# A hybrid decoder layer in fp32: the hidden-tile exchange moved from GpSimd's DMA queue to SyncE's, and three VectorE steps reordered

## What was changed

The sixteen exchange DMAs of each superblock are issued by SyncE instead of GpSimd: in a fast superblock behind its eight weight loads, in the others behind the seventh. In the fast superblocks the transpose into `squared` moves from behind piece 11 to behind piece 13 on VectorE, and the first two weight sums move from behind the split of piece 1 to ahead of the split of piece 0. GpSimd keeps only the pooling windows.

```diff
--- before.py
+++ after.py
@@ -86,7 +86,7 @@
 FAST_FREE = (-6, -4, -2, 0, 5, 9, 12, 12)
 COPY_P1_AT, ROUND_FAST_AT = 8, 17
 FOLD_AT = (15, 16, 17)
-MERGE_AT, PRODUCT_AT, SQUARE_H_AT, SPLIT_FAST_AT = 2, 4, 11, 18
+MERGE_AT, PRODUCT_AT, SQUARE_H_AT, SPLIT_FAST_AT = 2, 4, 13, 18
 
 
 U0, W0 = 48, 64
@@ -378,10 +378,22 @@
                           3 * AW + g * GROUP_COLS:3 * AW + (g + 1) * GROUP_COLS]
                      .rearrange("(t p) n -> p t n", p=P), MID_FIRST, c)
 
+            def exchange(n, dst):
+
+                sp.wait_ge(h_squared, n + 1)
+                for q in range(SB):
+                    for c in range(SB):
+                        for_half = dst[c * SQ:(c + 1) * SQ, :, :, :].rearrange(
+                            "p (t q) k j -> p t q (k j)", q=SB)[:, :, q, :]
+                        sp.dma_start(for_half, squared[q * SQ:(q + 1) * SQ, c, :, :]
+                                     .rearrange("p (t k) j -> p t (k j)", k=SB)).then_inc(h_turned, 16)
+
             def load_gate_up(f, i):
                 first, fi = gate_first(f, i), f["sb"] + i
                 for c in range(8):
                     load_wide(f["gate"] if c < 4 else f["up"], c % 4, i * QCOLS, first, c)
+                    if c == EXCHANGE_AT:
+                        exchange(fi - 1, turned)
 
             def load_fast(f, i, shift):
 
@@ -447,6 +460,8 @@
                         sp.dma_start(out_gain[:, :], norm_final.rearrange("(o d) -> o d", o=1)
                                      .broadcast_to((P, D))).then_inc(out_gain_landed, 16)
                     load_wide(f["down"], c % (FT // 4), c // (FT // 4) * QCOLS, first, c)
+                    if c == EXCHANGE_AT:
+                        exchange(f["sb"] + GATE_SBS - 1, last_turned)
 
             for f in ffns:
                 if f["turn"] == 0:
@@ -1458,11 +1473,10 @@
 
                 turn, first, fi = f["turn"] + 2 * i, fast_first(f, i), f["sb"] + i
                 nth = f["fast"] + i - 1
+                add_sum(nth, T1, turn, shift)
+                add_sum(nth, T3, turn, shift)
                 for p in range(FAST_PIECES):
                     split_fast(first, p, shift)
-                    if p == B11_1:
-                        add_sum(nth, T1, turn, shift)
-                        add_sum(nth, T3, turn, shift)
                     if p == B22:
                         add_sum(nth, T2, turn, shift)
                     if p == T2 - 1:
@@ -1795,23 +1809,8 @@
                     step(pool.tensor_scalar(cur, cur, 1.0 / WINDOWS[g], None, ALU.mult))
                     pool.tensor_tensor(own, cur, own, ALU.subtract).then_inc(pooled_hi_groups, 1)
 
-            def exchange(n, dst):
-
-                pool.wait_ge(h_squared, n + 1)
-                for q in range(SB):
-                    for c in range(SB):
-                        for_half = dst[c * SQ:(c + 1) * SQ, :, :, :].rearrange(
-                            "p (t q) k j -> p t q (k j)", q=SB)[:, :, q, :]
-                        pool.dma_start(for_half, squared[q * SQ:(q + 1) * SQ, c, :, :]
-                                     .rearrange("p (t k) j -> p t (k j)", k=SB)).then_inc(h_turned, 16)
-
-            for f in ffns:
-                for i in range(1, GATE_SBS):
-                    exchange(f["sb"] + i - 1, turned)
-                exchange(f["sb"] + GATE_SBS - 1, last_turned)
-                if f["turn"] == 0:
-                    pool.wait_ge(qk_ready, 4)
-                    far_windows()
+            pool.wait_ge(qk_ready, 4)
+            far_windows()
 
 
 TRIG_STEPS = 11
```

## The program it belongs to

```python
def swiglu(h, w_gate, w_up, w_down):
    return (jax.nn.silu(h @ w_gate) * (h @ w_up)) @ w_down

def reference(x, ...):
    x = x + 0.5 * swiglu(rmsnorm(x, norm_ffn1), w1_gate, w1_up, w1_down)
    h = rmsnorm(x, norm_mix); q, k, v, u = split(h @ w_in)
    x = x + concat(moba_attention(q, k, v), multiscale_pool(u, ...)) @ w_out
    x = x + 0.5 * swiglu(rmsnorm(x, norm_ffn2), w2_gate, w2_up, w2_down)
    return rmsnorm(x, norm_final)
```

## Baseline

| what | value |
|---|---|
| time, median of 3 (lowest to highest) | 1721.32 us (1721.05 to 1721.49) |
| the profiled execution: time, span | 1721.32 us, 1719.5 us |
| TensorE busy, granted clock | 1706.5 us (99%), 0.999 |
| VectorE, ScalarE, GpSimd busy | 1226.1, 845.6, 204.8 us |
| SyncE's queue (`q1`), share of 16 DMA engines | 332.51 MB, 58.7% |
| GpSimd's queue (`q0`), share of 16 DMA engines | 11.56 MB, 2.4% |
| exchange DMAs: count, size, median from issue to landing | 320, 32.0 KB, 5.6 us |
| gate loads: count, size, median from issue to landing | 84, 1024.0 KB, 5.3 us |
| output stores on SyncE's queue, landing min/median/max | 2.0/2.4/2.7 us |
| ScalarE waiting for the exchange: total, times | 84.6 us, 16 |

### Profiler output for the unedited kernel

How to read it: one execution, slowest core, us unless ns; L and a number is a source line. 1 busy time by engine, 2 the same in 40 slices (tenths; PEclk the granted TensorE clock), 3 DMA queues, 4 the chain that set the end, 5 groups by cost and what they waited for, 6 DMA issues and landing times.

```text
span 1719.5 us, 20848 instructions
## 1 busy us (share of the span) xinstructions
PE 1706.5 (99%) x7638; PEld 1414.8 (82%) x7638; DVE 1226.1 (71%) x1417; ACT 845.6 (49%) x989; POOL 204.8 (12%) x376
## 2 busy tenths in 40 slices
PE   9999999999999999999999999999999999999998
PEld 7788888888888888888888888888887888888886
DVE  7988888886555566587877888888888865554554
ACT  6555555554444444454554555555555554443443
POOL 0111111111110000000040001111111111100000
PEclk9999999999999999999999999999999999999999
DMA  8666666666665555665544565666666666655552
GB/s 293 190 215 216 213 214 217 213 209 209 207 208 196 196 195 191 209 202 192 170 153 164 196 196 179 216 214 214 213 217 197 216 220 203 232 190 193 193 195 98
DMA packets 186226, 346.28 MB, mean 201 GB/s; under 512 B 11768, under 2 KB 23984, under 8 KB 186032
## 3 DMA queue, kind: packets, MB, share of 16 engines
q1 hardware_dynamic: 172960, 332.51, 58.7%
q0 software_dynamic: 11264, 11.56, 2.4%
q10 hardware_dynamic: 1936, 1.32, 0.3%
HBM read 331.71 MB, written 2.10 MB: 194 GB/s over the span
## 4 chain that ended last, share of the span: by engine, by line
PE 96%; DVE 1%; issue 1%; ACT 1%; DMA 1%; POOL 0%; ACTq 0%; SPq 0%; DVEq 0%
PE banks L508 28%; PE banks L509 27%; PE banks L510 27%; PE banks L611 3%; PE banks L612 3%; PE banks L610 3%; PE banks L494 2%; PE banks L527 1%; PE banks L497 1%; POOL turned L1805 0%; DMA turned<-squared 0%; PE banks L704 0%; DVE w_lo L1412 0%; PE banks L728 0%; DVE w_lo L1181 0%
## 5 line engine op out<-in xcount | busy, mean ns | idle before, releaser
L1181 DVE TENSOR_TENSOR w_lo<-raw,w_hi 128x1024 fp32r<-128x1024 f32 x366 | 449.7, 1232 | 349.9 <-ACT w_hi L852 348.4
L852 ACT ACTIVATE w_hi<-raw 128x1024 fp32r<-128x1024 f32 x366 | 386.6, 1060 | 513.4 <-PE banks L510 487.6
L508 PE MATMUL banks<-w_hi,act 128*128 128x512 f32 x1280 | 499.1, 390 | 3.2 <-DVE w_lo L1412 3.2
L510 PE MATMUL banks<-w_lo,act 128*128 128x512 f32 x1280 | 498.0, 389 | 0.0
L509 PE MATMUL banks<-w_hi,act 128*128 128x512 f32 x1280 | 498.0, 389 | 0.0
L1412 DVE TENSOR_TENSOR w_lo<-raw,w_hi 128x1024 fp32r<-128x1024 f32 (+1 forms) x288 | 328.7, 1159 | 111.4 <-ACT w_hi L991 109.0
L991 ACT ACTIVATE w_hi<-raw 128x1024 fp32r<-128x1024 f32 (+1 forms) x288 | 286.9, 1010 | 223.7 <-PE banks L510 200.5
L508 PE MATMUL banks<-w_hi,h 128*128 128x512 f32 x832 | 323.8, 389 | 0.0
L510 PE MATMUL banks<-w_lo,h 128*128 128x512 f32 x832 | 323.7, 389 | 0.0
L509 PE MATMUL banks<-w_hi,h 128*128 128x512 f32 x832 | 323.7, 389 | 0.0
L508 PEld LDWEIGHTS banks<-w_hi,act 128*128 128x128 f32 x1280 | 240.3, 188 | 54.5 <-DVE w_lo L1412 4.4
(11 more groups left out here) (173 smaller groups left out, 1194.3 us busy)
## 6 DMA issues: line engine op xcount, KB each, us to landing
raw<-in_w_down SPq DMA_DIRECT2D x88, 1024.0 KB, 5.0
raw<-in_w_gate SPq DMA_DIRECT2D x84, 1024.0 KB, 5.3
raw<-in_w_up SPq DMA_DIRECT2D x84, 1024.0 KB, 5.5
raw<-in_w_in SPq DMA_DIRECT2D x32, 1024.0 KB, 5.2
raw<-in_w_out SPq DMA_DIRECT2D x16, 1024.0 KB, 5.0
turned<-squared POOLq DMA_DIRECT2D x320, 32.0 KB, 5.6
raw<-in_w_up SPq DMA_DIRECT2D x8, 512.0 KB, 9.2
raw<-in_w_gate SPq DMA_DIRECT2D x7, 512.0 KB, 9.5
```

The costliest lines, as they stand in the source:

```text
L508: pe.matmul(dst, operand[:, k, hi], w_hi[:, s, w], start=k == first, stop=False)
L510: mm = pe.matmul(dst, operand[:, k, hi], w_lo[:, s, w], start=False, stop=k == last)
L852: act_e.activation(w_hi[:, s, :], raw[:, (p // 2) % RAW_SLOTS, off:off + PIECE], ACT.Copy).then_inc(hi_ready, 1)
L1181: dve.tensor_tensor(w_lo[:, s, :], raw[:, (p // 2) % RAW_SLOTS, off:off + PIECE], w_hi[:, s, :].bitcast(F32), ALU.subtract).then_inc(lo_re ...
```

## Measured

Change in run time: +1.7%.

The changed kernel took 1750.39 us (1749.21 to 1752.24), 1.017 times the kernel before, with a 95% interval of 1.015 to 1.0191. That lies outside the predicted range of 1718.5 to 1728.0 us. The ratio compares fast runs only; one execution of the kernel before, at 2461.24 us, is not among them. The clock explains little of it: 0.998 was granted after, 0.999 before, and a thousandth of the span is 1.7 us.

The account below looks back on a forecast made before the run. TensorE was taken to bound the kernel, with only 3.2 us of stalls behind VectorE's weight rests; minus 1.4 us for the late exchange and nothing else gave 1720.2 us, range 1718.5 to 1728.0 us.

Parts of the forecast that it names:

- ScalarE's wait for the squares stays free: ScalarE, fast superblocks: the wait for the squares becomes 6.1 us, still free because up to about 6.46 us stalls nothing.
- The price of an issue: SyncE's queue: one exchange issue takes 0.39 us, so sixteen take 6.2 us.
- the lead of the loads covers the delay: SyncE's queue: the next superblock's first loads are pushed back by about 7 us, which their lead covers, narrowly for the sums.
- moving the sums changes nothing: VectorE, entry into the first fast superblock: sums ahead of piece 0 leave piece 2's split unmoved; the 1.8 us stall remains.
- The prediction's rival, 1749 us: SyncE issues cost GpSimd's price: squares 3.2 us later, wait 8.3 us, TensorE stalls 1.85 us per fast superblock; slower, chance 0.22.
- The gain that the prediction had seen: TensorE: the one 1.38 us stall behind a late exchange goes, minus 1.4 us on the whole time.

## Afterwards

### Why the prediction was wrong

The prediction, in a few words: the exchange on SyncE's queue brings the squares about 1 us later than before, ScalarE's wait of 6.1 us stays free, the next loads are pushed back by about 7 us, which their lead covers, and so nothing changes (1720.2 us).

**The main cause of the outcome is late weight loads.** In each of 16 fast superblocks SyncE waits for the squares and then issues sixteen exchange DMAs for 10.2 us, and the next superblock's first three loads stand behind that in the same in-order program. The third load lands 9.3 us after its own issue, ScalarE waits 4.33 us for it, and TensorE runs dry in front of pieces 0 and 2. With one of those loads issued ahead of the exchange, and all three parts of the change kept, the kernel took 1720.93 us instead of 1750.39 us. Between the transposes of two neighbouring superblocks lie 42.2 us in that kernel (1320.74 to 1362.93); between two of the changed kernel's stalls lie 44.1 us (1283.49 to 1371.68 for two). The difference of 1.9 us, times 16, is 30 us.

In the kernel before, the same loads came in time. The rows are those of a superblock without a stall: the split of piece 13, SyncE's first three loads for the next superblock, and the rounding of that superblock's piece 2:

```profile
1233.70 1.22 DVE L1412 TENSOR_TENSOR w_lo<-sums,w_hi 128x1024 fp32r<-128x1024 f32 x1
1235.09 0.37 SPq L393 DMA_DIRECT2D raw<-in_w_gate  x1
1238.71 0.37 SPq L393 DMA_DIRECT2D raw<-in_w_up  x1
1243.90 8.67 SPq L393 DMA_DIRECT2D raw<-in_w_gate  x2
...
1254.05 1.06 ACT L991 ACTIVATE w_hi<-raw 128x1024 fp32r<-128x1024 f32 x1 [2.09 <-PE banks L510]
```

- **That ScalarE's wait for the squares stays free: right, but its size by luck.** It was forecast at 6.1 us and was 97.8 / 16 = 6.1 us. Two of its terms were wrong and cancelled: sixteen issues took 10.2 us and not 6.2 us, and ScalarE went on 1.4 us behind the last of them (1360.36 to 1361.78) and not 5.2 us.
- **The price of an issue: the first term that was mis-sized.** It was read off a load of a constant, 0.39 us. An exchange DMA took 0.585 to 1.407 us on SyncE, 0.64 us from one to the next. So the first load left 11.7 us after the split of piece 13 (1348.96 to 1360.66). In the kernel before it had left 0.2 us after it (1234.92 to 1235.09): it was pushed back by 11.5 us, where about 7 us had been forecast.
- **That the lead of the loads covers the delay: the step that failed.** The prediction named only the sums as close, and they need the first two loads. The third, which piece 2 needs, moves behind both of them in the backlog; the three land 2.7 us apart. In the kernel before it left 9.0 us after the split of piece 13 (1234.92 to 1243.90), landed 6.5 us later, and lay ready 3.6 us before ScalarE began on piece 2 at 1254.05. In the changed kernel it left after 13.0 us and landed 9.3 us later. So it came 6.8 us later, against a lead of 3.6 us. At the forecast price the sixteen issues would have ended 4.0 us earlier, and the load would by estimate have come 2.8 us later (6.8 - 4.0), inside its lead; that is an estimate, and no run had that price.
- **That moving the sums changes nothing: right for the time.** With the sums back in their old place and the rest changed, the kernel took 1752.42 us (ratio 1.0166 to 1.02, where the changed kernel has 1.015 to 1.0191), and the two stalls of a superblock became one.
- **The prediction's rival, 1749 us, was right by number and wrong by cause.** It said that an issue on SyncE costs as much as on GpSimd, so that the squares come late, ScalarE waits 8.3 us and piece 18 stalls. The issues cost even more, but the squares landed sooner behind them, ScalarE waited 6.1 us, and the stalls stand in front of pieces 0 and 2. Late squares did occur where the exchange stayed on GpSimd, with the transpose later and the sums moved: 1757.3 us, and a stall in front of piece 18.
- **What the exchange on SyncE's queue is worth without the late transpose.** With the transpose back behind piece 11, the exchange on SyncE's queue and the sums still moved, the kernel took 1719.57 us, 0.9985 times the kernel before (0.9976 to 0.9995). The gain that the prediction had seen is there: the one stall of 1.38 us behind a late exchange is gone. How much of the gain the queue gives by itself is not shown.

The Trainium skill, page "DMA: Bandwidth & Descriptors", section "SWDGE vs HWDGE vs iDMA", says of DMAs issued from SyncE that hardware emits their descriptors, with "faster setup but less flexible". This case's traces agree for the time from issue to landing (a median of 1.9 us against 5.6 us on GpSimd's queue; 3.4 and 3.0 us on SyncE's in the two kernels in which a load had just been issued ahead of the exchange), and not for the time that the issuing engine is held: 10.2 us for sixteen on SyncE, 8.4 us on GpSimd.

### What to carry to other kernels

Before small transfers move onto a queue that feeds the bottleneck, count what that queue's engine does in order: the wait ahead of the transfers, their issues, and every load that stands behind them, down to the last one that the next stage needs early. Price an issue by a transfer of the same shape. Where two deadlines meet in one in-order program, moving a single load across the block can be worth all of the loss, here 29 us.

### What was not expected of the hardware

A 32 KB exchange DMA, between two places in on-chip memory, held SyncE longer (0.585 us at least) than the 1 MB weight loads right behind it (0.37 to 0.39 us): the size in bytes alone does not set the price of an issue. While SyncE issued them one after another, the DMA engines moved 51 GB/s, against about 400 GB/s with loads queued. And a stall costs TensorE more than its idle time: in the changed kernel 29 more stalls behind weight rests came with 10.3 us more of busy time, 0.36 us each, on top of 19.9 us of idle time in front of them. The ends of matmuls are modelled in the profile, and the clock of 0.998 against 0.999 can hold up to 1.7 us of it.
